# The two feed-forward input products by one level of Strassen, weight sums on GpSimd

## The edit

The gate tile and the up tile of one pair are taken as a two by two matter: the two halves of k (k tiles 0 to 3 and 4 to 7) against gate and up, and the two halves of the rows. One level of Strassen (in Winograd's form) replaces the 8 block products by 7, for pairs 1 to 21 of each block; pair 0 stays as it was. A pair is now 7 x 4 k tiles x 3 passes = 84 matmuls, each block product in one PSUM bank; three of the seven go on adding into a bank whose first value ScalarE has copied out. GpSimd makes four sums of weights for each pair and, once in each block, four sums of `x` blocks; ScalarE and VectorE round and split these sums too. VectorE puts gate and up together from the copies and the banks (up with its sign turned, so the `post` gain is -0.5). The product with silu is stored in float32, and it is split into high and low in seven chunks of rows around the end of the last pair (`SPREAD`), in the place of the `x` operands. Raw weights have two buffers; the loops over pairs are written out; the epsilon of the post norm is added as a term of the sum. The core of the diff, with indentation cut:

```diff
+wA = Split(f"{tag}_wa", A_W, KD, P)
+wR = Split(f"{tag}_wr", A_W + 2048, 2, 4, P)
+wB = Split(f"{tag}_wb", A_W + 4096, 4, P)
+wS = Split(f"{tag}_ws", A_W + 5120, 2, 4, P)
+sums_R = part(f"{tag}_sr", A_W + 2048 + 1024, 2, 4, P)
+sums_S = part(f"{tag}_ss", A_W + 5120 + 1024, 2, 4, P)
...
+P1, P2, P7, P5, P6, Q4, P3 = range(1, 8)
+def done(c, n=P3):
+    return 2 + 7 * (c - 1) + n if c else 2
+LAST = KF - 1
+SPREAD = [(0, 4, P1), (4, 8, P2), (8, 12, P7), (12, 16, P5), (16, 20, P6), (20, 21, Q4), (21, 22, Q4)]
+chunk_of = {k: n for n, (a, b, _) in enumerate(SPREAD) for k in range(a, b)}
...
+        def first_sums(c):
+            ex.landed(pool, c, 0)
+            ex.landed(pool, c, 1)
+            if c > 1:
+                pool.wait_ge(s_mm, done(c - 1, P7))
+            pool.tensor_tensor(sums_R[:, 1, :, :], raw[c % 2][0][:, 0:4, :], raw[c % 2][1][:, 0:4, :], ALU.add).then_inc(s_r, 1)
+            if c > 1:
+                pool.wait_ge(s_mm, done(c - 1, P5))
+            pool.tensor_tensor(sums_R[:, 0, :, :], raw[c % 2][1][:, 0:4, :], raw[c % 2][1][:, 4:8, :], ALU.add).then_inc(s_r, 1)
+        def second_sums(c):
+            pool.wait_ge(s_r, 4 * c - 2)
+            if c > 1:
+                pool.wait_ge(s_mm, done(c - 1, P6))
+            pool.tensor_tensor(sums_S[:, 0, :, :], sums_R[:, 0, :, :], raw[c % 2][0][:, 0:4, :], ALU.add).then_inc(s_r, 1)
+            pool.wait_ge(s_r, 4 * c - 1)
+            if c > 1:
+                pool.wait_ge(s_mm, done(c - 1, P3))
+            pool.tensor_tensor(sums_S[:, 1, :, :], sums_S[:, 0, :, :], raw[c % 2][0][:, 4:8, :], ALU.add).then_inc(s_r, 1)
+        pool.wait_ge(s_xg, 4)
+        pool.tensor_tensor(x.sums[x.T1], x.quarter(0, 0), x.quarter(0, 1), ALU.subtract).then_inc(s_sum, 1)
+        first_sums(1)
+        pool.wait_ge(s_xg, KD)
+        pool.tensor_tensor(x.sums[x.T3], x.quarter(0, 1), x.quarter(1, 1), ALU.subtract).then_inc(s_sum, 1)
+        pool.wait_ge(s_sum, 2)
+        pool.tensor_tensor(x.sums[x.T2], x.sums[x.T3], x.quarter(0, 0), ALU.subtract).then_inc(s_sum, 1)
+        second_sums(1)
+        pool.wait_ge(s_sum, 3)
+        pool.wait_ge(s_mm, done(0))
+        pool.tensor_tensor(x.sums[x.T4], x.sums[x.T2], x.quarter(1, 0), ALU.add).then_inc(s_sum, 1)
...
-def chunk(j, c):
-    for side in range(2):
-        pe.wait_ge(s_l[side], c + 1)
...
-        for k in range(KD):
-            m = product(pe, 4 * j + 2 * side, ws[side], k, x, k, k == 0, k == KD - 1)
-        m.then_inc(mm[side], 1)
-chunk(1, 1)
-with pe.Fori(1, KF // 2) as i:
-    for j in range(2):
-        chunk(j, 2 * i + j)
+        def quarter(bank, wh, wl, j, start):
+            xh, xl = x.block(j)
+            for k in range(KD // 2):
+                for n, (a, b) in enumerate([(wh, xh), (wh, xl), (wl, xh)]):
+                    m = pe.matmul(PS[:, bank, 0:HALF], a[:, k, :], b[:, k, :], start=(start and k == 0 and n == 0),
+                                  stop=(k == KD // 2 - 1 and n == 2), skip_group_check=True)
+            m.then_inc(s_mm, 1)
+        def pair(c):
+            b = 4 * (c % 2)
+            pe.wait_ge(s_lA, c)
+            if c > 2:
+                pe.wait_ge(s_hb, c - 2)
+            elif c == 2:
+                pe.wait_ge(s_gr, 1)
+            quarter(b, wA.h[:, 0:4, :], wA.l[:, 0:4, :], x.B11, True)
+            if c > 2:
+                pe.wait_ge(s_ga, c - 2)
+            quarter(b + 1, wA.h[:, 4:8, :], wA.l[:, 4:8, :], x.B21, True)
+            pe.wait_ge(s_lR, c)
+            if c == 1:
+                pe.wait_ge(nrm.root, 1)
+                pe.wait_ge(s_tl, 1)
+            elif c == 2:
+                pe.wait_ge(s_prod, 1)
+            else:
+                pe.wait_ge(s_ha, c - 2)
+            quarter(b + 2, wR.h[:, 1, :, :], wR.l[:, 1, :, :], x.T3, True)
+            if c == 1:
+                pe.wait_ge(s_tl, 2)
+                if pages is not None:
+                    pe.wait_ge(pages.s_vc, 1)
+            elif c > 2:
+                pe.wait_ge(s_gb, c - 2)
+            quarter(b + 3, wR.h[:, 0, :, :], wR.l[:, 0, :, :], x.T1, True)
+            pe.wait_ge(s_lS, c)
+            pe.wait_ge(s_c1, c)
+            if c == 1:
+                pe.wait_ge(s_tl, 3)
+            quarter(b, wS.h[:, 0, :, :], wS.l[:, 0, :, :], x.T2, False)
+            pe.wait_ge(s_lB, c)
+            pe.wait_ge(s_c7, c)
+            if c == 1:
+                pe.wait_ge(s_tl, 4)
+            quarter(b + 2, wB.h[:, :, :], wB.l[:, :, :], x.T4, False)
+            pe.wait_ge(s_e, c)
+            quarter(b + 3, wS.h[:, 1, :, :], wS.l[:, 1, :, :], x.B22, False)
...
+        for c in range(1, KF):
+            pair(c)
+        pe.wait_ge(s_gb, LAST - 1)
...
+                        if known(m) and m == 0 and q in [a for a, _, _ in SPREAD]:
+                            pe.wait_ge(s_hl, chunk_of[q] + 1)
...
+        def round_A(c):
+            ex.landed(act, c, 0)
+            if c > 1:
+                act.wait_ge(s_mm, done(c - 1, P2))
+            act.copy(wA.h, raw[c % 2][0]).then_inc(s_hA, 1)
...
+        def keep_first(c):
+            act.wait_ge(s_mm, done(c, P1))
+            act.copy(kept[c % 2][:, 0, :], PS[:, 4 * (c % 2), 0:HALF]).then_inc(s_c1, 1)
+        def keep_seventh(c):
+            act.wait_ge(s_mm, done(c, P7))
+            act.copy(kept[c % 2][:, 1, :], PS[:, 4 * (c % 2) + 2, 0:HALF]).then_inc(s_c7, 1)
+        def keep_second(c):
+            act.wait_ge(s_mm, done(c, P6))
+            act.copy(kept[c % 2][:, 2, :], PS[:, 4 * (c % 2), 0:HALF]).then_inc(s_c2, 1)
...
+        def round_h(n):
+            a, b, freed = SPREAD[n]
+            act.wait_ge(s_mm, done(LAST, freed))
+            act.wait_ge(s_prod, b)
+            act.copy(hh[:, a:b, :], h[:, a:b, :]).then_inc(s_hh, 1)
...
+            scaled(k)
         if tail is not None:
             nrm.prime(act, 2)
+        round_A(1)
+        round_R(1)
+        if tail is not None:
             nrm.take_root(act, 6, KD)
+        round_x(2, x.T3)
+        round_x(2, x.T1)
+        round_B(1)
+        round_x(3, x.T2)
+        round_S(1)
+        for c in range(1, KF):
+            if c > 1:
+                round_S(c)
+            silu(c - 1)
+            keep_first(c)
+            if c == 1:
+                round_x(4, x.T4)
+            if c < LAST:
+                round_A(c + 1)
+            else:
+                round_out(0, 0)
+            keep_seventh(c)
+            if c == LAST:
+                round_h(0)
+            keep_second(c)
+            if c < LAST:
+                round_R(c + 1)
+                round_B(c + 1)
+        for n in range(1, 4):
+            round_h(n)
         round_out(1, 0)
+        round_h(4)
+        silu(LAST)
+        round_h(5)
+        round_h(6)
...
+        def rest_of_R(c):
+            dve.wait_ge(s_hR, c)
+            dve.wait_ge(s_r, 4 * c - 1)
+            dve.tensor_tensor(wR.l, sums_R, wR.h_f32, ALU.subtract).then_inc(s_lR, 1)
...
+        def gate_first_half(c):
+            dve.wait_ge(s_c1, c)
+            dve.wait_ge(s_mm, done(c, P2))
+            dve.tensor_tensor(gate[c % 2][:, 0:HALF], kept[c % 2][:, 0, :], PS[:, 4 * (c % 2) + 1, 0:HALF], ALU.add).then_inc(s_ga, 1)
+        def difference(c):
+            dve.wait_ge(s_c7, c)
+            dve.wait_ge(s_mm, done(c, P5))
+            dve.tensor_tensor(part_e[c % 2], PS[:, 4 * (c % 2) + 3, 0:HALF], kept[c % 2][:, 1, :], ALU.subtract).then_inc(s_e, 1)
+        def up_second_half(c):
+            dve.wait_ge(s_e, c)
+            dve.wait_ge(s_c2, c)
+            dve.tensor_tensor(h[:, c, HALF:T], part_e[c % 2], PS[:, 4 * (c % 2), 0:HALF], ALU.add).then_inc(s_hb, 1)
+        def up_first_half(c):
+            dve.wait_ge(s_mm, done(c, Q4))
+            dve.tensor_tensor(h[:, c, 0:HALF], kept[c % 2][:, 2, :], PS[:, 4 * (c % 2) + 2, 0:HALF], ALU.subtract).then_inc(s_ha, 1)
+        def gate_second_half(c):
+            dve.wait_ge(s_mm, done(c, P3))
+            dve.tensor_tensor(gate[c % 2][:, HALF:T], kept[c % 2][:, 2, :], PS[:, 4 * (c % 2) + 3, 0:HALF], ALU.add).then_inc(s_gb, 1)
+        def gate_scaled(c):
+            dve.wait_ge(s_ga, c)
+            dve.wait_ge(s_gb, c)
+            dve.tensor_tensor(gate[c % 2], gate[c % 2], rstd[:, :], ALU.mult).then_inc(s_gr, 1)
+        def hidden(c):
+            dve.wait_ge(s_silu, c + 1)
+            dve.wait_ge(s_ha, c)
+            dve.wait_ge(s_hb, c)
+            dve.tensor_tensor(h[:, c, :], h[:, c, :], gate[c % 2], ALU.mult).then_inc(s_prod, 1)
...
+        rest_of_A(1)
+        rest_of_R(1)
+        rest_of_x(1, x.T3)
+        rest_of_x(2, x.T1)
+        rest_of_B(1)
+        rest_of_S(1)
         dve.wait_ge(nrm.root, 2)
+        for side in range(2):
+            dve.wait_ge(s_mm, side + 1)
+        dve.tensor_tensor(cut(gate[0]), both(0), cut(rstd[:, :]), ALU.mult).then_inc(s_gr, 1)
+        rest_of_x(3, x.T2)
+        dve.wait_ge(s_silu, 1)
+        dve.scalar_tensor_tensor(cut(h[:, 0, :]), cut(gate[0]), -1.0, both(2), ALU.mult, ALU.mult).then_inc(s_prod, 1)
```

(197 more changed lines are left out.)

203 lines of the change are left out of this document (83 added, 120 removed).

## The computation

```python
def rmsnorm(x, g):
    xf = x.astype(jnp.float32)
    y = xf * lax.rsqrt(jnp.mean(xf * xf, axis=-1, keepdims=True) + EPS)
    return (y * g.astype(jnp.float32)).astype(x.dtype)

def swiglu(x, w_in, w_out):
    gate, up = jnp.split(x @ w_in, 2, axis=-1)
    return (jax.nn.silu(gate) * up) @ w_out

def ffn_sublayer(x, pre_g, post_g, w_in, w_out):
    return x + 0.5 * rmsnorm(swiglu(rmsnorm(x, pre_g), w_in, w_out), post_g)
```

## Baseline

| what | value |
|---|---|
| time, median of 3 runs | 1876.53 us (1874.7 to 1879.04) |
| span of the profiled execution | 1878.5 us |
| TensorE matmul busy | 1695.3 us, 90% |
| TensorE weight load busy | 1587.7 us, 85% |
| VectorE busy | 821.0 us, 44% |
| ScalarE busy | 604.1 us, 32% |
| GpSimd busy | 100.0 us, 5% |

### One profiled run, no edit

How to read it: one execution, slowest core, us unless ns; L and a number is a source line. 1 busy time by engine, 2 the same in 40 slices (tenths; PEclk the granted TensorE clock), 3 DMA queues, 4 the chain that set the end, 5 groups by cost and what they waited for, 6 DMA issues and landing times. The chain is left out here.

```text
span 1878.5 us, 39205 instructions
## 1 busy us (share of the span) xinstructions
PE 1695.3 (90%) x16443; PEld 1587.7 (85%) x16443; DVE 821.0 (44%) x1481; ACT 604.1 (32%) x964; POOL 100.0 (5%) x125
## 2 busy tenths in 40 slices
PE   3489999999979999999869898786997999999997
PEld 2479999999979999997756676456996999999996
DVE  4544344332243125745655665545426344343223
ACT  0132222221134212224337665335316222222122
POOL 0000000000000000101200001441000000000000
PEclk8789999999989999997879999898998999999998
DMA  9724444342211353312252002763311322323321
GB/s 290 252 59 148 150 137 148 112 114 83 87 50 58 84 117 80 78 49 67 66 145 56 26 20 70 243 212 110 95 57 45 88 80 78 88 79 92 91 77 50
DMA packets 260605, 189.34 MB, mean 101 GB/s; under 512 B 30020, under 2 KB 228160, under 8 KB 260323
## 3 DMA queue, kind: packets, MB, share of 16 engines
q1 hardware_dynamic: 247176, 167.13, 30.3%
q10 hardware_dynamic: 13308, 20.47, 3.5%
HBM read 176.14 MB, written 24.81 MB: 107 GB/s over the span
## 5 line engine op out<-in xcount | busy, mean ns | idle before, releaser
L519 PE MATMUL PS<-f_x_h,f_w_h 128*128 128x288 f32 x1408 | 305.4, 299 | 15.6 <-DVE f_w_l L843 8.0
L519 PE MATMUL PS<-f_x_h,f_w_l 128*128 128x288 f32 x1408 | 303.4, 297 | 0.0
L519 PE MATMUL PS<-f_x_l,f_w_h 128*128 128x288 f32 x1408 | 303.4, 297 | 0.0
L519 PEld LDWEIGHTS PS<-f_x_h,f_w_h 128*128 128x128 f32 x1408 | 229.1, 190 | 17.9 <-DVE f_w_l L843 9.2
L519 PEld LDWEIGHTS PS<-f_x_l,f_w_h 128*128 128x128 f32 x1408 | 228.9, 190 | 0.0
L519 PEld LDWEIGHTS PS<-f_x_h,f_w_l 128*128 128x128 f32 x1408 | 228.7, 190 | 0.0
L779 ACT CAST f_w_h<-f_raw 128x1024 fp32r<-128x1024 f32 x88 | 92.2, 1048 | 399.4 <-PE PS L519 347.8
L519 PE MATMUL PS<-f_h_h,f_out_w_h 128*128 128x288 f32 x704 | 150.9, 296 | 0.0
L519 PE MATMUL PS<-f_h_h,f_out_w_l 128*128 128x288 f32 x704 | 150.7, 296 | 0.0
L519 PE MATMUL PS<-f_h_l,f_out_w_h 128*128 128x288 f32 x704 | 150.7, 295 | 0.0
L839 DVE TENSOR_TENSOR f_out_w_l<-f_out_raw,f_out_w_h 128x1408 fp32r<-128x1408 f32 x32 | 52.0, 1625 | 188.7 <-ACT f_out_w_h L773 188.7
(11 more groups left out here) (406 smaller groups left out, 3010.2 us busy)
## 6 DMA issues: line engine op xcount, KB each, us to landing
f_raw<-in_ffn_w_in SPq DMA_DIRECT2D x88, 512.0 KB, 3.9
f_out_raw<-in_ffn_w_out SPq DMA_DIRECT2D x32, 704.0 KB, 4.7
mq_raw<-in_w_in SPq DMA_DIRECT2D x20, 512.0 KB, 3.8
arena<-in_cache_slc_kv SPq DMA_DIRECT2D x40, 256.0 KB, 3.3
arena<-in_cache_cmp_kv ACTq DMA_DIRECT2D x32, 256.0 KB, 9.9
arena<-in_cache_cmp_kv SPq DMA_DIRECT2D x32, 256.0 KB, 10.8
arena<-in_cache_win_kv SPq DMA_DIRECT2D x8, 1024.0 KB, 8.4
mo_raw<-in_w_out SPq DMA_DIRECT2D x16, 512.0 KB, 4.3
```

The costliest lines, as they stand in the source:

```text
L519: m = pe.matmul(PS[:, bank + half, 0:HALF], a[:, wk, :], b[:, xk, half * HALF:(half + 1) * HALF], start=start and j == 0, stop=stop and j ...
```

## A guess before measuring

The prediction took TensorE to set the time: 504 matmuls fewer remove 67.2 us, 18 us come back through x sums, splitting h and more waits, 49 us net. Predicted 1827 us, range 1812 to 1850.

## On the chip

Run time went down by 2.4%.

The kernel after takes 1830.12 us (median of 4 runs, 1825.81 to 1839.01) against 1877.78 us (4 runs, 1874.7 to 1881.57) in the runs beside it: ratio 0.9762, 95% interval 0.9726 to 0.9798, about 48 us faster. The profiled executions span 1878.5 us before and 1828.4 us after.

A forecast was written before the change was run, and what follows sets the result against it.

The forecast's parts named there:

- the count of matmuls: TensorE in both blocks: 12 of 96 matmuls gone from each of 21 pairs, 504 x 0.1333 = 67.2 us off the path.
- the rate would hold: TensorE's matmuls in the pairs: shape stays 128x288, so 0.1333 us each is kept though consecutive matmuls share one bank.
- sums, splits and copies would stay ahead of TensorE in steady state: Steady pairs: VectorE 7.8 us, ScalarE about 5.6, GpSimd 4.5 in 11.2 us; operands ready some 3 us ahead of TensorE.
- GpSimd's sum of 512 columns: Weight sums on GpSimd, four a pair: between 728 and 1930 ns, say 1.13 us each, 4.5 us together.
- the way to a slower kernel: Steady pairs: GpSimd-VectorE slowdown or 1.9 us sums make the loop 13.2 us, about 1908 us; slower by over 0.2%: 0.06.
- the x sums, made behind the row norm's root, would give back 4 us in the first block: Pair 1, first block: four x sums, rounded and split behind the root, make TensorE wait an estimated 4 us.
- the 7 us for the x sums in the second block: Pair 1, second block: TensorE waits an estimated 7 us for x sums, where only about 1 us was thought lost before.
- The sums of 1,152 columns: GpSimd's four x sums needed by pair 1: about 2.2 us each, then rounded and split.
- splitting h: End of each block's last pair: 22 x 576 columns, about 15 us on VectorE, mostly hidden behind the output product; 2 us per block.
- the more frequent waits between shorter groups: TensorE: more waits between shorter groups of matmuls give back about 3 us.
- 18 us back: Whole kernel: x sums, splitting h and more waits give back 18 us in all, leaving 49 us net.

## Afterwards

### Why the prediction was right, and where its terms were off

The cause of the gain is the count of matmuls, with TensorE bound in both blocks: 504 fewer at 0.1333 us is 67.2 us, of which about 17 us come back, nearly all at the start of the second block. The forecast was 1827 us, the measured time is 1830.1 us, 48 us less than the kernel before.

That the rate would hold though consecutive matmuls now add into one bank: right. The kernel after runs 1,668 matmuls in 222.67 us, 0.1335 us each, against 0.1333 us before. With one block product of every pair issued twice, 12 matmuls more, 20 pairs grew by 32.0 us, 0.1333 us for each matmul, and the kernel by 62 us, to 1892.1 us, above the 1877.8 us of the kernel before.

That sums, splits and copies would stay ahead of TensorE in steady state: right. In the pairs after the first TensorE doesn't wait, though VectorE is busy 145.5 of 200 us between 1450 and 1650 us (73%, where 7.8 of 11.2 us was forecast, 70%); 0.6 us a pair of this is the scaling of the gate held up by a GpSimd sum, 1.33 us instead of about 0.75. GpSimd's sum of 512 columns was put at 1.13 us; it takes 1.29 us, and the first of each pair 2.09 us, because it is issued while a VectorE split runs. The slack bore it. So the way to a slower kernel, a pair's loop longer than 12.8 us, did not come about.

That the x sums, made behind the row norm's root, would give back 4 us in the first block: right in kind, and 2.4 us in size. In the kernel after TensorE waits 3.46 us there for the first split of pair 1's weights. VectorE stands at a step of the cached pages' values until TensorE has ended pair 0, and the split then takes 2.76 us beside GpSimd's last x sum, where it takes 1.21 us later on. In another execution, of a kernel with the same first block, the waits were 1.91 us for that split and 2.33 us for the split of an x sum, and with the x sums left out only the 1.91 us remained, and the block up to its output product took 254.5 instead of 257.4 us. So the x sums are the cost there, by their splits or by the collision with a weight split, as it falls.

The step that was mis-sized is the 7 us for the x sums in the second block, "where only about 1 us is lost now"; the sum used the whole 7, and 2.7 us were lost before. What came back was 14.1 us: in the opening stretch, from the second block's first matmul to the last quarter of its pair 1, 47.0 us for 30.2 us of TensorE's work, 16.8 us are lost where 2.7 us were lost before. With the x sums, their rounding and their splitting left out (the kernel then computes something else) that stretch took 33.9 us and the kernel 1817.8 us. As 1.8 us of waiting moved ahead of the stretch in that run, 11.3 of the 14.1 us are shown to be the x sums' chain. Two things made it longer than thought. The sums of 1,152 columns take 2.66 us on GpSimd undisturbed, not 2.2 us, and the three late ones took 2.66, 3.54 and 3.56 us. And GpSimd's sums and VectorE's two-input operations kept each other out, which the forecast had only as a danger for the steady pairs: two splits that take 2.61 us together took 5.03 us. With the last x sum held until those splits were through, TensorE's wait fell from 6.54 to 4.12 us and pair 1, from its first matmul to its last quarter, from 20.9 to 18.6 us, so 2.3 us of the loss are shown to be this collision. The whole stretch was 44.3 us in that run: a clock that rose sooner took another 1.5 us off it, and a slower loop beside pair 0 put 1.0 us on. Moving the collision elsewhere was no cure: with all weight sums of pair 1 made first the stretch was 46.4 us, with GpSimd held until the loop that adds up the residual was through 49.2 us. These three are read from one profiled execution each. The waits in the stretch come to 10.8 us; most of the other 6 us are matmuls at the lower clock, as at its very start and again after the 6.54 us wait. From the windows of the kernel after, with the granted clock as the third number from the end:

```profile
1390.40:1395.00 4.60, 4.55 (x17) 4.13 (x17) 4.42 (x6) 2.91 (x5) 0.00 (x0) 0.50 0.82 228
...
1424.00:1428.00 4.00, 1.46 (x6) 1.49 (x7) 4.00 (x3) 0.64 (x1) 1.18 (x1) 0.50 0.00 0
1428.00:1432.00 4.00, 3.79 (x20) 3.56 (x18) 4.00 (x4) 1.90 (x3) 1.42 (x2) 0.67 0.61 174
```

0.50 is the 1.2 GHz level: before the fall at 1424 us TensorE had stood idle since about 1420 us. The 24 matmuls after the wait took 5.3 us (1426.54 to about 1431.8) where 3.2 us is their work.

Three terms were too large and made up for it: the 4 us of the first block; splitting h, the product with silu, at the end of the last pair, put at 2 us a block, which shows as waits of 0.4 us a block; and the more frequent waits between shorter groups, put at 3 us, which come to 0.3 us in the second block by the two rates (1,668 matmuls, 0.0002 us each). So the total of 18 us back is close to the 17 us found by luck: its terms offset one another. What stays open is how the 11.3 us of the x sums divide between pure work, collisions and the lower clock; no run took the collisions away while the sums stayed.

### What to carry to other kernels

Where TensorE runs without a break, a matmul taken away was worth its full pitch (the time from one matmul to the next) while each helper engine's work for a stage, counted in order, stayed well under the new stage time: here 8.2 us of VectorE in 11.2. The price of such a rearrangement lies at the edges: list what the first shortened stage needs that the old one didn't, follow it through each engine's queue from the moment its last input exists, and count two-input VectorE operations as one after the other with GpSimd's, not beside them. Preparation that can only start on the last part of an input is, as far as this case goes, best placed beside matmuls that don't need it; no run here tried that.

### What the runs showed of the hardware

A VectorE operation with two inputs in SBUF and a GpSimd sum did not run side by side. In the kernel after, VectorE's 0.82, 0.75 and 0.81 us operations became 2.67, 1.84 and 1.83 us beside GpSimd sums and fell back when GpSimd was held; the blocked time is in the operation's own duration, not in an idle row. The Trainium skill says the same (SBUF — State Buffer, section Who interferes with whom): the two engines share a port pair as an exclusive lock, and a VectorE operation with two SBUF inputs contends with GpSimd's reads. By that rule the operations with an input in PSUM should be free of it, and the trace agrees: the 288-column VectorE sums that read PSUM stay at means of 443 to 458 ns in the 20 pairs between 150 and 380 us. One of them, from a later pair of the kernel after, lies wholly inside a GpSimd sum:

```profile
1602.63 0.46 DVE L1078 TENSOR_TENSOR f_e<-PS,f_kept 128x288 f32<-128x288 f32 x1 [0.55 <-PE PS L814]
```

```profile
1601.10 2.14 POOL L770 TENSOR_TENSOR f_sr<-f_raw,f_raw 128x512 f32<-128x512 f32 x1 [3.54 <-PE PS L814]
```

The gate scaling of 576 columns with both inputs in SBUF is issued while a GpSimd sum runs and takes 1326 ns; the product with silu has the same shape and both inputs in SBUF too, but no GpSimd sum beside it, and takes 747 ns.

Seven groups of 12 matmuls in single banks, with a wait between the groups, kept a pitch of 0.1335 us, where longer groups alternating between two banks had 0.1333 us. Writing out the loops over pairs raised what the two instruction queues moved from 1.72 to 2.21 MB, and no wait of TensorE for it shows in the pairs.
